# Token columns selected on the chip, weights converted on first use, and 16-bit tokens written back in pass one

**Profile.** How to read it: one execution, slowest core, us unless ns; L and a number is a source line. 1 busy time by engine, 2 the same in 40 slices (tenths; PEclk the granted TensorE clock), 3 DMA queues, 4 the chain that set the end, 5 groups by cost and what they waited for, 6 DMA issues and landing times.

```text
span 2548.7 us, 39068 instructions; the slowest of 8 cores (2535.0 to 2548.7 us)
## 1 busy us (share of the span) xinstructions
PE 1891.8 (74%) x10676; PEld 859.0 (34%) x10676; DVE 1297.6 (51%) x2821; ACT 1427.3 (56%) x2296; POOL 230.3 (9%) x246
## 2 busy tenths in 40 slices
PE   4764444665888777878788777898878888866795
PEld 2431122333443332433333333333323333323342
DVE  0100014535455554467766755556474564565686
ACT  1200112322565665767877577889668798943462
POOL 1000000100000000001111100111010021110131
PEclk9977677777898876898999888999889999987897
DMA  9799976753242104411121421221141112142232
GB/s 165 128 160 143 156 136 127 115 97 76 50 79 49 27 15 152 110 52 52 67 69 47 143 101 29 73 70 67 59 160 48 55 65 79 65 145 83 83 133 92
DMA packets 59757, 230.78 MB, mean 91 GB/s; under 512 B 7248, under 2 KB 25248, under 8 KB 45216
## 3 DMA queue, kind: packets, MB, share of 16 engines
q0 software_dynamic: 19952, 104.19, 22.9%
q1 hardware_dynamic: 35248, 122.01, 14.0%
q10 hardware_dynamic: 4352, 2.10, 0.3%
HBM read 272.55 MB, written 51.25 MB: 127 GB/s over the span
## 4 chain that ended last, share of the span: by engine, by line
PE 43%; ACT 14%; DVE 13%; DMA 13%; issue 12%; another core or an unknown queue 3%; ACTq 1%; DVEq 1%; POOL 0%; SPq 0%; POOLq 0%
PE PS L864 9%; PE PS L479 6%; PE PS L962 5%; ACT ARENA L1147 4%; PE PS L856 4%; PE PS L823 3%; DMA ARENA<-ckt 3%; PE PS L807 3%; ACT ARENA L1143 3%; PE PS L827 2%; DMA ARENA<-xot 2%; PE PS L842 2%; DMA sgr<-ARENA 2%; DMA mk_o<-ARENA 2%
## 5 line engine op out<-in xcount | busy, mean ns | idle before, releaser
L864 PE MATMUL PS<-ARENA 128*128 128x512 bf16 (+1 forms) x2080 | 444.3, 367 | 48.0 <-DVE ARENA L1726 32.0
L1143 ACT ACTIVATE ARENA<-PS 128x1024 f32<-128x1024 f32 (+4 forms) x333 | 299.8, 900 | 201.1 <-PE PS L810 92.6
L1241 ACT ACTIVATE ARENA<-PS 128x1024 bf16<-128x1024 f32 (+3 forms) x320 | 287.5, 898 | 72.2 <-PE PS L827 65.4
L479 PE MATMUL PS<-ARENA 128*128 128x512 bf16 (+1 forms) x1096 | 275.2, 407 | 57.1 <-DMA ARENA<-w_v 32.7
L1147 ACT ACTIVATE ARENA<-ARENA 128x1024 bf16<-128x1024 f32 (+4 forms) x333 | 310.6, 933 | 1.3
L864 PEld LDWEIGHTS PS<-ARENA 128*128 128x128 bf16 x2080 | 190.1, 102 | 274.6 <-issue 107.1
L1626 DVE TENSOR_TENSOR ARENA<-ARENA 128x1024 bf16<-128x1024 bf16 (+3 forms) x288 | 174.3, 605 | 121.2 <-ACT ARENA L1147 86.7
L1900 POOL TENSOR_TENSOR ARENA<-ARENA 128x512 f32<-128x512 f32 (+1 forms) x88 | 147.4, 1675 | 717.3 <-DVE ARENA L1751 717.3
L807 PE MATMUL PS<-ARENA,KT 64*128 64x512 bf16 (+3 forms) x640 | 161.3, 371 | 58.6 <-ACT ARENA L1241 58.0
L962 PE MATMUL PS<-ARENA 128*128 128x512 bf16 (+1 forms) x748 | 182.2, 395 | 29.7 <-DVE ARENA L1762 29.6
L1302 ACT ACTIVATE ARENA<-PS,CONVP 128x512 f32<-128x512 f32 (+1 forms) x220 | 151.4, 699 | 87.3 <-PE PS L864 71.2
(11 more groups left out here) (189 smaller groups left out, 2254.3 us busy)
## 6 DMA issues: line engine op xcount, KB each, us to landing
ARENA<-w_up SPq DMA_DIRECT2D x40, 1024.0 KB, 5.0
ARENA<-xu POOLq DMA_DIRECT2D x16, 1024.0 KB, 13.3
ARENA<-w_dn SPq DMA_DIRECT2D x16, 1024.0 KB, 4.9
ARENA<-lnp POOLq DMA_DIRECT2D x24, 512.0 KB, 5.2
w_up<-w_up POOLq DMA_DIRECT2D x10, 1024.0 KB, 34.7
ARENA<-xot POOLq DMA_DIRECT2D x16, 512.0 KB, 8.7
ARENA<-w_o SPq DMA_DIRECT2D x8, 1024.0 KB, 5.8
ARENA<-w_q SPq DMA_DIRECT2D x8, 1024.0 KB, 5.8
```

The source lines that it names most:

```text
L479: ins = pe.matmul(PS[0:rows, b, :], xt(kc), wt[:, kc, :], start=kc == 0, stop=kc == 7)
L864: ins = pe.matmul(PS[:, b, 0:n], wslot(*wkey)[:, kc, fc * 128:(fc + 1) * 128], XT[:, kc, c0:c0 + n], start=kc == 0, stop=kc == 7)
L1143: act.activation(out=EXPZ_of(z, rows), in_=z, func=AF.Exp, scale=0.125).then_inc(*mark("expz", *key))
L1241: act.activation(out=ATT[it["x"]][:, :, it["q0"]:512], in_=z_of(it), func=AF.Exp, scale=0.125).then_inc(*read_mark("z", *it["job"]))
```

**Starting point.**

- time, median of 3 runs: 2634.7 us (2577.54 to 2665.75)
- time of the profiled execution: 2550.26 us
- its span, slowest core (all cores 2535.0 to 2548.7): 2548.7 us
- TensorE / VectorE / ScalarE / GpSimd busy: 74% / 51% / 56% / 9%
- mean granted TensorE clock, share of full speed: 0.861
- HBM read and written in the span: 272.55 MB, 51.25 MB
- X8 load (1024 KB in bf16, converting), issue to landing, median: 13.3 us (shortest 8.0, longest 49.5)
- XO load (512 KB in bf16, converting): 8.7 us
- conversion of a w_up block, memory to memory: 34.7 us
- load of a converted w_up block (1024 KB): 5.0 us
- share of 16 DMA engines: queue of GpSimd (104.19 MB) / of SyncE (122.01 MB): 22.9% / 14.0%

**Computes.**

```python
rq, rk, rv, rg, sq, sk, sv = jnp.split(x @ w_in, IN_SPLITS, axis=-1)   # 7 blocks of 512 columns
rq, rk = rope(split_heads(rq, 4), pos), rope(split_heads(rk, 4), pos) * RET_DK ** -0.5
ro, ret_state = retention(rq, rk, rv, ret_s0, 64)                      # recurrent, chunk by chunk
ro = merge_heads(ro * rsqrt(mean(ro ** 2) + RMS_EPS)) * silu(rg)
so = merge_heads(stick_breaking_attention(sq, k_all, v_all, pos))      # 8 heads of 64, all earlier keys
x = layer_norm(ALPHA * x + concat(ro, so) @ w_o, ln1_g, ln1_b)
x = layer_norm(ALPHA * x + memory_attention(x, mem_k, mem_v, w_q_mem, w_o_mem), ln2_g, ln2_b)
f, conv_state = conv_ffn(x, conv_past, w_up, conv_w, conv_b, w_down)   # width 3, silu(a) * g, D_FF 2816
x = layer_norm(ALPHA * x + f, ln3_g, ln3_b)
```

**Patch.**

- The input xot (own columns) is gone. `own_columns` makes XO on VectorE out of X8, as FO times the odd blocks plus FS times the even ones (FS = 1 - f, FO = f), four operations for each of the 16 units.
- The conversions from memory to memory are gone. In slot 0 of the dense stage GpSimd loads the float32 weights straight into WS with conversion (weight i + 3 when the last use of weight i is over), and SyncE writes the bf16 block back for slots 1 to 3. Weights 0 to 2 are loaded at the end of pass two.
- In pass one SyncE writes every X8 back as bf16 to `xur`; in pass two, and for its first two tiles at the end of pass one, SyncE loads X8 from there.
- The first tile and its weights come in two halves; the constants C16 are loaded later, the second memory weights (w_v) earlier, and some buffers change places so that the memory keys and values and LNG do not overlap X8 or weights of the passes.

```diff
@@ -86,6 +86,9 @@
     def dma_mark(name, *key):
         return mark(name, *key, by=16)
 
+    def x_loaded(n):
+        return after("x%s%d" % ("8" if n < 8 else "r", n % 2), n)
...
@@ -135,6 +137,7 @@
     sqr = nc.dram_tensor("sqr", [8, 128, 4, 256], BF16, kind="Internal").ap()
     sgr = nc.dram_tensor("sgr", [16, 128, 512], BF16, kind="Internal").ap()
     mkr = nc.dram_tensor("mkr", [128, 8, 256], BF16, kind="Internal").ap()
+    xur = nc.dram_tensor("xur", [8, 128, 4096], BF16, kind="Internal").ap()
     mvr = nc.dram_tensor("mvr", [128, 2, 1024], BF16, kind="Internal").ap()
 
     def T(name, shape, dt):
...
-    pa = Place(a_x8)
+    pa = Place(a_x8 + 8192)
     SRS, SR16 = pa([128, 2, 512], F32), pa([128, 2, 512], BF16)
     SCM = KBF[0][:, 0, 0:4 * NM].rearrange("p (h q) -> p h q", h=4)
 
     pb = Place(0)
     MKT, MV = pb([128, 8, 256], BF16), pb([128, 2, D], BF16)
+    XB, LNG = [pb([128, D], BF16) for i in range(2)], pb([128, D], F32)
+    assert pb.at == a_w3
...
@@ -483,11 +508,15 @@
             x8 = X8[u % 2]
             for i in range(4):
                 b = claim("a", "sk", u, i)
-                if i == 0:
-                    pe.wait_ge(*after("x8%d" % (u % 2), u))
-                    if u == 0:
+                if i == 0 and u == 0:
+                    pe.wait_ge(*after("win5h"))
+                    pe.wait_ge(*after("x8h"))
+                if i == 0 and u:
+                    pe.wait_ge(*x_loaded(u))
+                for kc in range(8):
+                    if i == u == 0 and kc == 4:
                         pe.wait_ge(*after("win5"))
-                for kc in range(8):
+                        pe.wait_ge(*after("x80", 0))
                     ins = pe.matmul(PS[:, b, :], WIN[5][:, kc, i * 128:(i + 1) * 128], x8[:, kc, :], start=kc == 0, stop=kc == 7)
                 ins.then_inc(*full_mark("sk", u, i))
             pe.wait_ge(*after("xo", u))
...
@@ -1380,8 +1409,27 @@
             dve.tensor_tensor(out=BNDS[:, :, :, 0], in0=BNDS[:, :, :, 0], in1=USTS[:, :, :, 0], op=ALU.add).then_inc(*mark("bnds", 1))
             dve.wait_ge(*after("bnds", 1))
 
+        def own_columns(n):
+
+            src = X8[n % 2][:, :, :].rearrange("p k (i a c) -> p k i a c", i=2, a=2)
+            dst = XO[:, :, :].rearrange("p k (i c) -> p k i c", i=2)
+            if n:
+                dve.wait_ge(*(full("g", 2 * n - 1) if n < 9 else full("q", 2 * (n - 9) + 1)))
+            dve.wait_ge(*x_loaded(n))
+            for i in range(2):
+                ins = dve.tensor_scalar(out=dst[:, :, i, :], in0=src[:, :, i, 1, :], scalar1=FO, scalar2=None, op0=ALU.mult)
+            ins.then_inc(*mark("xo_f", n))
+            dve.wait_ge(*after("xo_f", n))
+            for i in range(2):
+                ins = dve.scalar_tensor_tensor(out=dst[:, :, i, :], in0=src[:, :, i, 0, :], scalar=FS, in1=dst[:, :, i, :], op0=ALU.mult,
+                                               op1=ALU.add)
+            ins.then_inc(*mark("xo", n))
+
         def project_first(u):
             x = u % 2
+            if u == 0:
+                dve.wait_ge(*after("x8h"))
+                own_columns(0)
             for i in range(2):
                 if i == 0 and u == 1:
                     dve.wait_ge(*after("mst0"))
@@ -1400,6 +1448,8 @@
                     dve.wait_ge(*after("v_out%d" % x, u - 2))
                 dve.wait_ge(*after("vs", u, i))
                 copy(STGV[x][:, i, :], PS[:, bank("sv", u, i), 0:256], "sv", u, i)
+            if u < 7:
+                own_columns(u + 1)
 
         def mixed_first():
             dve.wait_ge(*full("msk"))
...
@@ -1778,56 +1830,65 @@
 
         def load_x8(n):
             if n >= 2:
-                pool.wait_ge(*after("pe_end", *(("p1", n - 2) if n < 10 else ("p2", n - 10))))
+                pool.wait_ge(*after("pe_end", "p1", n - 2))
+                pool.wait_ge(*after("xo", n - 2))
+                pool.wait_ge(*after("xr_out", n - 2))
             pool.dma_start(out=X8[n % 2][:, :, :], in_=xu[n % 8]).then_inc(*dma_mark("x8%d" % (n % 2), n))
 
-        def load_xo(n):
-            if n:
-                pool.wait_ge(*(full("g", 2 * n - 1) if n < 9 else full("q", 2 * (n - 9) + 1)))
-            pool.dma_start(out=XO[:, :, :], in_=xot[n % 8]).then_inc(*dma_mark("xo", n))
-
-        def convert(lo, hi):
-            for n, (key, (src, dst)) in enumerate(WB.items()):
-                if lo <= n < hi:
-                    pool.dma_start(out=dst, in_=src).then_inc(*dma_mark("cv%d" % (n // 4), n))
+        def load_weight(i):
+
+            key, nm, src, nk, ncols, wb = WL[i]
+            flat = WS[i % 3].rearrange("p k n -> p (k n)")
+            if nm == "cache":
+                n = key[2]
+                pool.dma_start(out=flat[:, 0:2048].rearrange("p (a b) -> p a b", a=8), in_=cmk[n]).then_inc(*dma_mark("wc%d" % (i % 3), i))
+                pool.dma_start(out=flat[:, 2048:4096].rearrange("p (a b) -> p a b", a=2), in_=cmv[n]).then_inc(*dma_mark("wc%d" % (i % 3), i))
+            else:
+                pool.dma_start(out=flat[:, 0:nk * ncols], in_=WB[wb][0]).then_inc(*dma_mark("wc%d" % (i % 3), i))
+
+        def next_weight(i):
+
+            if i < len(SLOT0):
+                pool.wait_ge(*w_free(i))
+                if WL[i - 3][1] != "cache":
+                    pool.wait_ge(*after("wb%d" % (i % 3), i - 3))
+                load_weight(i)
 
         def init():
-            load_win(5)
-            load_x8(0)
-            load_xo(0)
-            load_win(4)
-            pool.dma_start(out=C16[:, :], in_=cb16).then_inc(*dma_mark("c16"))
-            for cb in (3, 6):
+            for k0, k1, nm, x0 in ((0, 4, "win5h", "x8h"), (4, 8, "win5", "x80")):
+                pool.dma_start(out=WIN[5][:, k0:k1, :], in_=w_in[5, :, k0:k1, :]).then_inc(*dma_mark(nm))
+                pool.dma_start(out=X8[0][:, k0:k1, :], in_=xu[0, :, k0:k1, :]).then_inc(*(dma_mark(x0) if k0 == 0 else dma_mark(x0, 0)))
+            for cb in (4, 3, 6):
                 load_win(cb)
             load_x8(1)
             pool.dma_start(out=XMT[:, :, :], in_=xmt).then_inc(*dma_mark("xmt"))
 
...
-            if u == 7:
+            if u == 6:
                 for cbk in range(2):
-                    pool.wait_ge(*full(*(("sk", 7, 3), ("sv", 7, 3))[cbk]))
+                    pool.wait_ge(*full(*(("sk", 7, 3), ("sq", 7, 1))[cbk]))
                     pool.dma_start(out=MW[1, cbk][:, :, :], in_=WD["w_v"][cbk].rearrange("p (k n) -> p k n", k=8)).then_inc(*dma_mark("mw1%d" % cbk))
 
         def project_second(u, j):
-            if j == 7:
-                if u < 6:
-                    load_x8(u + 10)
-                if u < 5:
-                    convert(14 + 2 * u, 16 + 2 * u)
+            if j == 7 and u == 7:
+                pool.wait_ge(*full("rk", 7, 3))
+                load_weight(0)
+                pool.wait_ge(*after("pe_end", "p2", 7))
+                load_weight(1)
 
         def retention_step(u, j):
-            if j == 3 and u < 7:
-                load_xo(u + 9)
+            if u == 7 and j == 4:
+                pool.wait_ge(*full("q", 15))
...
@@ -1920,6 +1973,9 @@
         for kind, *a in PLAN:
             if kind in run:
                 run[kind](*a)
+            if kind == "d" and a[0] == 0:
+                for i in LAST_USE.get(tuple(a[1:]), ()):
+                    next_weight(i + 3)
 
 
     def sp_program(sp):
@@ -1936,12 +1992,25 @@
             sp.wait_ge(*done(*job))
             load_rope(rope_n[key] + 3)
 
+        def load_x8(n):
+            sp.wait_ge(*after("pe_end", *(("p1", n - 2) if n < 10 else ("p2", n - 10))))
+            sp.wait_ge(*after("xo", n - 2))
+            if n < 10:
+                sp.wait_ge(*after("xr_out", n - 2))
+            sp.dma_start(out=X8[n % 2].rearrange("p a b -> p (a b)"), in_=xur[n % 8]).then_inc(*dma_mark("xr%d" % (n % 2), n))
+
         def init():
             for dst, src in ((CF, cf32), (CONVP, convp), (USTS_IN, scv)):
                 sp.dma_start(out=dst[:], in_=src).then_inc(*dma_mark("consts"))
 
         def project_first(u):
             x = u % 2
+            if u == 0:
+                sp.wait_ge(*after("x8h"))
+            sp.wait_ge(*x_loaded(u))
+            if u:
+                sp.wait_ge(*after("xr_out", u - 1))
+            sp.dma_start(out=xur[u], in_=X8[x].rearrange("p a b -> p (a b)")).then_inc(*dma_mark("xr_out", u))
             sp.wait_ge(*done("sk", u, 0))
             sp.wait_ge(*done("sk", u, 1))
             sp.dma_start(out=k_o[u], in_=STGK[x][:, :, :]).then_inc(*dma_mark("k_out%d" % x, u))
...
@@ -1954,6 +2023,8 @@
             for i in range(4):
                 sp.wait_ge(*done("sv", u, i))
             sp.dma_start(out=v_o[u], in_=STGV[x][:, :, :]).then_inc(*dma_mark("v_out%d" % x, u))
+            if u > 5:
+                load_x8(u + 2)
 
         def mixed_first():
             sp.wait_ge(*done("msk"))
@@ -1992,6 +2063,8 @@
         def project_second(u, j):
             if j < 4:
```

(88 more changed lines are left out.)

**Predicted.** Pass one was taken as bound by the DMA engines, not TensorE. Gains of 85, 30 and 35 us less costs of 15 and 15 made 120 us off 2550; with 25 us for slower timed runs, 2455 us, range 2380 to 2540.

**Outcome.** Faster: a run takes 7.5% less time than it did.

| | before | changed |
|---|---|---|
| time, median | 2606.1 us (2553.4 to 2665.8, 4 runs) | 2389.1 us (2373.2 to 2453.9, 4 runs) |
| ratio | | 0.925, 95% interval 0.915 to 0.935 |
| span of the profiled execution | 2548.7 us | 2371.7 us |
| first product of the memory keys (pass one is over) | 332.9 us | 208.6 us |
| first product of the dense stage | 990.8 us | 803.1 us |

What follows compares the result with a forecast made beforehand.

Steps and rivals of the forecast that it cites:

- What bounds pass one: Pass one, 192 to 320 us: bound by DMA engines, busy 98%, not TensorE, which works 27 and 29 of 64 us.
- Pass one, 85 us expected: Pass one: becomes bound by TensorE, units and samples' projections end near 245 instead of 333 us, 85 us less.
- a unit of 96 full matmuls: TensorE in pass one: a unit takes 21 us at the measured clock, about 26 at this stretch's clocks.
- The first matmul: Start of pass one: first matmul near 30 us instead of 47, within the 85 us.
- Memory weights: Wait for w_v: of its 32.7 us and the slow stores behind it, some 30 us go.
- Sample keys: Wait for ckt, which queues behind conversions: of 45.0 us some 35 go.
- 15 us for VectorE: Cost of four VectorE operations per unit: hidden in pass one, at times on the path in pass two, 15 us.
- Slot 0 of the dense stage: Converting weight loads, 13.3 against 5.0 us, exposed only where a ring buffer frees just before use: 15 us cost.
- the strongest way to the other side: Slot 0: all 24 weight loads exposed by 8 us and more, about 200 us, time stays 2600 us; slower: chance 0.04.
- The sum: Whole kernel: 150 us gained less two costs of 15 us, 120 us less than the profiled 2550 us.
- slower executions: Timed runs before lay above the profiled execution, up to 2666 us; 25 us allowed for that.

**Why the prediction was right, and where it was off.**

The main cause of the outcome: the 24 conversions of weights from memory to memory, which the two passes had carried, are gone. While they were queued, transfers that somebody waited for landed late, in pass one the stores of the gate, and ScalarE and then TensorE stood behind these. With all of them put back into the changed kernel the time was 2533.5 us, 0.991 of before, so about nine tenths of the gain went with them. With the own columns loaded and the tokens read in float32 as before, so that the missing conversions and some earlier or halved loads were all that was left of the change, the kernel took 2385.6 us, 0.931 of before, against 0.925 for the whole change. With all 24 issued in one burst in pass two instead, pass one ended as in the changed kernel (205.6 us), but the kernel was still 130 us longer, because VectorE and TensorE then waited for a rope table.

- **What bounds pass one.** The prediction said the DMA engines, through waits of TensorE on an ACT copy held by a late store, on the own-column input and on the second memory weights. These waits went as it said: ScalarE waited 150.8 us for stores of the gate before and 16.4 us after, and 152.5 us when the conversions were put back. But the busy share of the DMA engines was no sign of it: it stayed at 0.89 and 0.98 in the changed kernel from 64 to 192 us, while TensorE worked 63 of 64 us. What counts is how late a transfer lands that somebody needs. And with the conversions put back, 53.5 us of TensorE's waits were for token tiles, held up by the new write back, so that run comes near the old time in part by a wait that the kernel before did not have.
- **Pass one, 85 us expected, 124.3 us measured. This is the term that was mis-sized.** The prediction took 26 us for a unit of 96 full matmuls "at the clocks of this stretch", and an end near 245 us. The units came every 20.76 us and pass one ended at 208.6 us; for seven units the 5.2 us make 37 us, nearly the whole miss of 39. The step from 21 to 26 us fits the mean granted clock of pass one, 0.81, and the error was to apply the mean of a stretch with pauses to work that would no longer pause. Windows of pass one, first the kernel before, then the changed one (stretch, busy time and instructions of PE, PEld, DVE, ACT and POOL, granted clock, DMA share, GB/s):

```profile
0.00:333.00 333.00, 193.39 (x977) 99.14 (x978) 37.27 (x70) 47.66 (x83) 22.39 (x46) 0.81 0.93 150
0.00:208.60 208.60, 181.00 (x976) 93.55 (x977) 62.70 (x102) 49.37 (x83) 13.35 (x28) 0.98 0.94 196
```

The busy time of TensorE fell only from 193.4 to 181.0 us. From the first matmul of the second unit on, seven units, it fell from 159.6 us in 267 to 145.6 us in 147.6: about 14 us came from the clock and 105 us from waits that were gone. The clock had been low mostly in the pauses and for a few matmuls behind each, as this line of the kernel before shows, eight matmuls behind a pause of 13.71 us:

```profile
208.67 3.57 PE L491 MATMUL PS<-ARENA 128*128 128x512 bf16 x8 [13.71 <-ACT ARENA L1046]
```

They took 3.57 us (1.2 GHz), and each eight in an unbroken run take 1.73 us (2.4 GHz). In the changed kernel the granted clock from 64 to 192 us was 1.00. The page "TensorE: Matmul & The Clock Gate" of the Trainium skill, in its Part 1, says that the default state is throttled and that activity releases the throttle; the traces agree, with 0.67 where TensorE worked 29 of 64 us and 1.00 where it worked 63.

- **The first matmul, expected at 30 us instead of 47.** Both numbers were off. The 47 us were where a DMA piece of the chain of waits ended; the first matmul had come at 21.0 us, and the halved first loads brought it to 13.8 us. Little came of it: the second unit began at 66.1 us before and at 60.9 us after.
- **Memory weights, 30 us expected, 28.8 us measured.** From the first product of the memory keys to the first load of the sample keys it took 73.9 us before and 45.1 us after, with the wait of 32.7 us for the second memory weights gone.
- **Sample keys, 35 us expected, less 15 us for VectorE; together, 20 us against 34.6 us measured.** The wait for the sample keys fell from 45.0 to 3.4 us. VectorE did 25 us more in pass two, and little of that lay on the path: with the selection undone and the inputs loaded instead, the stretch from the memory keys to the dense stage took 605.0 us, not less than the 594.5 us of the changed kernel.
- **Slot 0 of the dense stage, 15 us expected, 11.3 us measured.** What the prediction named as the strongest way to the other side, that every one of 24 loads would be exposed by 8 us and more, did not come: the converting loads took 10.8 us at the median, and TensorE waited for them 8.5 us in all.
- **The sum.** The step from 333 to 245 us is 88 us and was entered as 85, which changes little. 120 us were expected against the profiled execution and 177.0 us measured there; the 2455 us expected hold 25 us for slower executions, and the median was 2389.1 us, near the lower end of the range of 2380 to 2540 us. Of the 57 us that the sum lacked, 39 lie in pass one and 15 in pass two.
- **What the prediction did not part.** It put the conversions and the own-column loads into one term. Loading the own columns again cost about 1% (spans of 2394.7 and 2371.7 us, ratios 0.936 and 0.925 with overlapping intervals), and dropping the 16-bit write back cost nothing (2370.5 us, ratio 0.925 in both). The store takes what the cheaper read gives: without it pass one was 5.0 us shorter, and the dense stage began only 1.1 us sooner.

**What to carry to other kernels.**

A background transfer is not free because nobody waits for it: ask which transfers that somebody waits for share its engines, and how few buffers stand behind them. Before a stretch is costed as "bound by TensorE", count its matmuls at the full clock if the pauses are to go, not at the mean clock of a stretch that has the pauses in it. And the place of an issue in the program is not its time: an engine without waits issues everything at once, so a transfer that is to be spread out needs something to wait for.

**What the runs showed of the hardware.**

- A transfer that converts from float32 to bf16 from memory to memory took 8.7 us of all 16 engines for each MB written (205 us for 23.6 MB, a difference of two kernels; by the same difference 8.4 us with only the 14 of pass one put back and 8.1 us with all 24 in pass two), one that converts into SBUF 5.0 us (441 us for 87.41 MB). While a burst of 23 conversions was queued, the engines moved 113 to 122 GB/s at a share of 0.95 to 1.01; in pass one without conversions 208 to 210 GB/s at 0.89 to 0.98. Both count what was written.
- A queue that is filled ahead delays the other one far beyond the size of its transfers: with 23 conversions queued a load of 96 KB took up to 128.0 us instead of 2.0 us and one of 1 MB up to 98.7 us instead of 5.2 us, and with the 24 conversions put back at their old places 128 KB stores took 35.1 us at the median instead of 13.4 us. These times run from issue, so they hold what stood ahead in the same queue, too. The page "DMA: Bandwidth & Descriptors" of the Trainium skill, in "Queues, rings and completion order", says that each engine takes turns between the queues that have work, a whole packet at a time. The delays here show the sharing, but not a fair share for a small transfer; no run here tells what the turns were.
- Granted clock and busy time of TensorE in the windows of these traces: 0.50 where TensorE did nothing for 64 us, 0.67 to 0.72 where it worked 27 to 29 of 64 us with pauses, 1.00 where it worked 63.
